# Last-stage weight slots of a decoder layer in two halves: one DMA, one split and one wait per half

**Profiler page.** The page is one execution under the profiler, slowest core; times in us unless marked ns, Lnnn a source line. Parts: engine busy times, 40 slices in busy tenths (PEclk is TensorE's granted clock), DMA queues, the critical chain, the costliest instruction groups (busy, mean ns, idle before and its releaser), DMA issues.

```text
span 702.8 us, 11427 instructions; the slowest of 8 cores (689.8 to 702.8 us)
## 1 busy us (share of the span) xinstructions
PE 665.3 (95%) x4504; PEld 627.8 (89%) x4504; DVE 503.7 (72%) x714; ACT 393.7 (56%) x608; POOL 102.6 (15%) x104
## 2 busy tenths in 40 slices
PE   2999979999999999999999999999998998999785
PEld 2999969999999999999999999999997876887664
DVE  3867896766765766676576667657678899986685
ACT  4645654463555455455545545554566876866563
POOL 1210140014004101500410150041011100000000
PEclk9999998999999999999999999999999999999999
DMA  8922323003401400230141033013479899999993
GB/s 239 315 82 71 90 55 96 32 6 87 150 1 45 137 31 3 88 121 2 41 140 32 1 88 123 1 41 111 146 228 313 266 268 304 292 286 305 270 307 98
DMA packets 25781, 93.38 MB, mean 133 GB/s; under 512 B 4720, under 2 KB 9840, under 8 KB 20224
## 3 DMA queue, kind: packets, MB, share of 16 engines
q1 hardware_dynamic: 25728, 92.65, 43.9%
HBM read 87.85 MB, written 0.52 MB: 126 GB/s over the span
## 4 chain that ended last, share of the span: by engine, by line
PE 69%; issue 21%; DVE 4%; DMA 3%; ACT 1%; SPq 0%; POOL 0%; POOLq 0%; ACTq 0%
PE banks L547 9%; PE banks L546 9%; PE banks L548 8%; PE banks L526 8%; PE banks L525 8%; PE banks L527 8%; PE banks L604 3%; PE banks L627 2%; PE banks L585 2%; PE banks L586 2%; DMA x_rows<-in_norm_mix_g 1%; DMA w_raw<-in_w_units 1%; DVE w_lo L981 1%; PE banks L471 1%; DVE k_stack L999 1%
## 5 line engine op out<-in xcount | busy, mean ns | idle before, releaser
L546 PE MATMUL banks<-w_lo,hn_hi 128*128 128x256 f32 (+1 forms) x520 | 147.0, 283 | 0.5 <-DVE w_lo L981 0.5
L547 PE MATMUL banks<-w_hi,hn_lo 128*128 128x256 f32 (+1 forms) x520 | 146.4, 282 | 0.0
L548 PE MATMUL banks<-w_hi,hn_hi 128*128 128x256 f32 (+1 forms) x520 | 146.4, 281 | 0.0
L525 PE MATMUL banks<-hn_hi,w_lo 128*128 128x344 f32 (+1 forms) x384 | 125.4, 327 | 0.0
L526 PE MATMUL banks<-hn_lo,w_hi 128*128 128x344 f32 (+1 forms) x384 | 124.0, 323 | 0.0
L527 PE MATMUL banks<-hn_hi,w_hi 128*128 128x344 f32 (+1 forms) x384 | 123.6, 322 | 0.0
L546 PEld LDWEIGHTS banks<-w_lo,hn_hi 128*128 128x128 f32 (+1 forms) x520 | 97.1, 187 | 1.2 <-issue 0.9
L548 PEld LDWEIGHTS banks<-w_hi,hn_hi 128*128 128x128 f32 (+1 forms) x520 | 97.4, 187 | 0.3
L547 PEld LDWEIGHTS banks<-w_hi,hn_lo 128*128 128x128 f32 (+1 forms) x520 | 97.1, 187 | 0.2
L981 DVE TENSOR_TENSOR w_lo<-w_raw,w_hi 128x1024 fp32r<-128x1024 f32 x58 | 72.6, 1254 | 10.9 <-ACT w_hi L680 10.5
L525 PEld LDWEIGHTS banks<-hn_hi,w_lo 128*128 128x128 f32 x384 | 72.8, 190 | 0.0
(11 more groups left out here) (222 smaller groups left out, 1445.3 us busy)
## 6 DMA issues: line engine op xcount, KB each, us to landing
hn_raw<-in_w_rows SPq DMA_DIRECT2D x31, 1024.0 KB, 11.2
w_raw<-in_w_units SPq DMA_DIRECT2D x58, 512.0 KB, 5.4
f_raw<-in_w_rows SPq DMA_DIRECT2D x10, 1024.0 KB, 9.9
att<-in_x SPq DMA_DIRECT2D x6, 512.0 KB, 11.9
rope<-rope SPq DMA_DIRECT2D x64, 43.0 KB, 1.9
first_raw<-in_w_rows SPq DMA_DIRECT2D x2, 1024.0 KB, 7.8
rope<-in_w_units SPq DMA_DIRECT2D x3, 512.0 KB, 6.2
mask<-in_w_units SPq DMA_DIRECT2D x3, 512.0 KB, 5.8
```

The source lines that it names most:

```text
L525: pe.matmul(out, lo(slot, k, P), x_hi, start=(k == 0), stop=False)
L546: pe.matmul(out, x_hi, lo(slot, k % 4, 2 * P), start=(k == 0), stop=False)
L547: pe.matmul(out, x_lo, hi(slot, k % 4, 2 * P), start=False, stop=False)
L548: mm = pe.matmul(out, x_hi, hi(slot, k % 4, 2 * P), start=False, stop=(k == KT - 1))
```

**Old kernel.**

| what | value |
|---|---|
| time, median of 3 runs | 702.5 us (698.98 to 709.57) |
| profiled execution, its time | 704.67 us |
| its span (first to last instruction, slowest core) | 702.8 us |
| spans of the 8 cores | 689.8 to 702.8 us |
| PE busy | 665.3 us (95%) |
| DVE busy | 503.7 us (72%) |
| ACT busy | 393.7 us (56%) |
| bytes moved by the core's DMA | 93.38 MB |

**Reference program.**

```python
hn = rmsnorm(h, norm_mix_g[layer])
proj = hn @ w_in[layer]
qa, ka, va, qb, kb, vb, ga, gb = jnp.split(proj, split_idx, axis=-1)
# differential attention (8 heads) -> oa, stick-breaking attention (16 heads) -> ob
...
ua = oa @ w_out_a[layer]
ub = ob @ w_out_b[layer]
merged = jax.nn.sigmoid(ga) * ua + jax.nn.sigmoid(gb) * ub
h = h + merged @ w_out[layer]
hm = rmsnorm(h, norm_mlp_g[layer])
h = h + jnp.square(jax.nn.relu(hm @ w_up[layer])) @ w_down[layer]
...
h = rmsnorm(h, norm_final_g)
return h[:, N_META:]
```

**Modification.** A slot of the last stage is loaded by two DMAs of eight 128-column blocks each, on the same semaphore, which therefore counts to 32 per slot. ACT still waits for the whole slot (32), then makes the high part by two instructions of 1024 columns; DVE makes the low part by two, each behind its own half of the high part. TensorE waits for the first half before its first six matmuls of a slot and for the second half before the other six. Slots 0 and 1, which are split in the stage before, are split whole as they were. The last slot keeps its two DMAs on two semaphores, each awaited by its own half.

```diff
     def loaded(self, n):
-        return self.sem(n), 16 if n < 2 else 16 * ((n - 2) // RAW2 + 1)
+        return self.sem(n), 32 if n < 2 else 32 * ((n - 2) // RAW2 + 1)
+
+    def load(self, sp, n, a):
+
+        for part in range(2):
+            k = slice(8 * part, 8 * part + 8)
+            sp.dma_start(self.place(n)[:, k, :], self.weights(n, a)[:, k, :]).then_inc(self.sem(n), 16)
...
-            sp.dma_start(rows.place(n), rows.weights(n, a)).then_inc(rows.sem(n), 16)
+            rows.load(sp, n, a)
...
+    def parts_done(n, part):
+
+        return 2 + 2 * (n - 2) + part + 1 if n >= 2 else n + 1
+
     def split_done(n):
 
-        return w_lo_done, n + 1
+        return w_lo_done, parts_done(n, 1)
...
-            pe.wait_ge(w_lo_done, slot + 1 + (slot == N - 1 and tiles4[0] > 0))
+            for_part = {0: 0, 2: 1}[tiles4[0]] if len(tiles4) == 2 else 0
+            pe.wait_ge(w_lo_done, parts_done(slot, for_part))
...
             for k in tiles4:
+                if k == 2 and len(tiles4) == 4 and slot >= 2:
+                    pe.wait_ge(w_lo_done, parts_done(slot, 1))
...
-            if n == N - 1:
-                for part in range(2):
+            for part in range(2):
+                if n == N - 1:
                     act.wait_ge(last_loaded[part], 16)
-                    act.activation(tiles_of(n, part)[0], tiles_of(n, part)[2], ACT.Copy).then_inc(w_hi_done, 1)
-                return
-            act.activation(high_part(n), rows.place(n), ACT.Copy).then_inc(w_hi_done, 1)
+                act.activation(tiles_of(n, part)[0], tiles_of(n, part)[2], ACT.Copy).then_inc(w_hi_done, 1)
...
-            if n == N - 1:
-                for part in range(2):
-                    dve.wait_ge(w_hi_done, n + 1 + part)
-                    dve.tensor_tensor(tiles_of(n, part)[1], tiles_of(n, part)[2], tiles_of(n, part)[0], ALU.subtract).then_inc(w_lo_done, 1)
-                return
-            dve.wait_ge(w_hi_done, n + 1)
-            dve.tensor_tensor(low_part(n), rows.place(n), high_part(n), ALU.subtract).then_inc(w_lo_done, 1)
+            for part in range(2):
+                dve.wait_ge(w_hi_done, parts_done(n, part))
+                dve.tensor_tensor(tiles_of(n, part)[1], tiles_of(n, part)[2], tiles_of(n, part)[0], ALU.subtract).then_inc(w_lo_done, 1)
```

**Outcome.** Run time went up by 3.0%.

The changed kernel took 721.86 us (median of 4 runs, 719.81 to 724.33), the kernel before 702.36 us beside it: a ratio of 1.0296 with a 95% interval of 1.0242 to 1.0349. Between the medians it became slower by 19.5 us, and by the ratio by 3.0%.

What follows compares the result with a forecast made beforehand. The prediction took weight transfers to bound the last stage. At most 2.7 us gained on PE's end, less about 1 us of DVE delay, gave about -1.7 us: 701 us, range 693 to 711 us.

Steps and rivals of the forecast that it cites:

- What bounds the stage: Last stage: weight transfers set the pace, DMA share 1.02 at 600-620 us and 0.98 at 660-680 us.
- The change moves the same bytes: Last-stage weight loads: bytes unchanged, the last half still beginning on ACT at 688.85 us.
- the final sum: Whole kernel: -2.7 us on PE's end plus about 1 us of DVE delay, about -1.7 us.
- The way to the other side: Last-stage transfers: twice as many, half the size, 5% slower over 130 us, 6.5 us, 709 us; slower by over 2%: 0.10.
- The gain on latency: PE's waits for low parts, last stage: most of 5.4 us recoverable, at most 2.7 us by PE's end.
- The added cost on ACT and DVE: About 42 slots: some 6 us more on DVE, 8 us on ACT; DVE delay may push PE about 1 us.

**Why the prediction was wrong.**

The prediction said 701 us, 1.7 us faster, in a range of 693 to 711 us; measured were 721.86 us beside 702.36 us.

**What bounds the stage: right.** It said that the weight transfers set the pace of the last stage, from a DMA share of 0.98 to 1.02 there. They do: in the changed kernel the last half slot lands 18.2 us later and the span is 17.3 us longer.

**"The change moves the same bytes": true, and the step that failed.** From it the prediction took the end of the transfers, 688.85 us, as fixed, both in the gain of 2.7 us and in the final sum, where a slower transfer rate has no term. The end moved to 707.05 us. The main cause is the packets. A whole slot was read from HBM in 8 KB packets although its SBUF buffer has gaps. Half a slot, taken as a slice of its blocks, is read in 512 B packets, as short as the pieces that are written. The transfer rate (mean of the 8 cores, 570 to 670 us) fell from 298 to 260 GB/s, which over 37.75 MB is an estimated 18.6 us. With one load of 1 MB a slot but reads of 512 B with unused bytes between them, the kernel took 724.46 us, a ratio of 1.0353, and with the same short reads without unused bytes 726.70 us, a ratio of 1.0297. So short reads alone, with no load divided, give a loss of the size of the change's.

The parts can be estimated. All 43 slots read in 512 B packets cost 3.5%; 31 of 43, as in the changed kernel, are 2.5%. Dividing only the other 12, whose buffers have no gaps, cost 0.75%. That makes 3.3%, against 3.0% measured. How much of the 2.5% is the length of a packet and how much the way in which the short reads lie in HBM is not separated: with the same packets as the changed kernel, but each half contiguous in HBM, the rate was 268 GB/s and the ratio 1.0189.

**The way to the other side: the right place, the wrong mechanism and size.** It said that twice as many transfers of half the size might move 5% fewer bytes per second, 709 us. The rate fell by 12.8%. It was not the number of transfers: with the packets held at 512 B, one load a slot and two loads a slot both moved 256 GB/s. The 5% came from no row. The kernel before could have warned, as it already loads its last slot by such halves. This is its DMA view from 682 to 690 us, in which the last slot lands:

```profile
DMA packets 2293, 2.02 MB, mean 252 GB/s; under 512 B 64, under 2 KB 2112, under 8 KB 2240
```

Of these packets 2,112 - 64 = 2,048 have 512 B or more and less than 2 KB: 128 partitions x 16 blocks of 512 B.

**The gain on latency: found in the waits, not in the time.** It said that halved splits would recover up to 2.7 us, most of PE's 5.4 us of waits for low parts. The waits did go. In the profiled executions, from 560 us on, they were 0.5 to 5.4 us a core before, mean 3.1, and with whole loads and halved splits 0.0 to 2.2 us, mean 0.4. The 5.4 us were the longest of the eight cores. PE's waits for low parts on core 0 before (us in total, times, longest):

```profile
PE banks L1517 <- DVE f_lo L1626: 5.0, 6, 2.0
PE banks L1517 <- DVE k_stack L1626: 0.4, 1, 0.4
```

With whole loads and halved splits, on core 4, where they are longest:

```profile
PE banks L1528 <- DVE k_stack L1631: 1.1, 2, 1.0
PE banks L1528 <- DVE f_lo L1631: 1.1, 2, 0.7
```

But with whole loads and halved splits the kernel took 700.27 us, ratio 1.0006 with an interval of 0.9976 to 1.0035, so a gain of 1.7 us (0.24%) can neither be shown nor ruled out; over the executions that enter this ratio the spans of all cores average 693.2 us against 693.5 us.

The 2.7 us themselves were sized too large. They rest on 6 matmuls (1.4 us) after the last half is split, so on an end 3.7 us after ACT begins that half. But PE was behind by more: on core 0 it ran the 24 matmuls of the last two slots from 689.47 to 695.25 us without a pause. The last matmul of the slots before had begun at 688.98 us, so the first of these begins after the last half has reached ACT at 688.85 us:

```profile
689.47 0.50 PE L1517 MATMUL banks<-f_lo,f_rt 128*128 128x512 f32 x1
```

From the last half on ACT to the end of the last matmul it was 6.8 us before (mean of 8 cores) and 6.0 us with whole loads and halved splits (mean of the six cores whose clock had not fallen), so some 0.7 us was gained there.

In the profiled execution with whole loads and half splits the slowest core was one whose granted TensorE clock had fallen. Core 2 of it, windows of 20 us:

```profile
600.00:620.00 20.00, 20.00 (x84) 16.72 (x83) 18.37 (x20) 14.41 (x18) 0.00 (x0) 0.81 1.00 309
620.00:640.00 20.00, 20.00 (x80) 16.67 (x79) 16.96 (x17) 14.68 (x17) 0.00 (x0) 0.81 0.98 285
```

There PE is busy throughout at a granted clock of 0.81 and starts 80 to 84 matmuls in 20 us, where core 0 of the kernel before started 93 at 1.00. In the 20 us ahead of it the clock was 1.00 and PE was busy for 18.08 us. PE of this core never waits for low parts, and it ends at 701.7 us, while six others end at 687 to 697 us. This does not explain the missing gain in general: in eight of the ten executions of this kernel no core's mean clock was under 0.989.

**The added cost on ACT and DVE: sizes right, effect nil.** The halves measured 1.05 us on ACT and 1.22 us on DVE, as forecast. Without the divided loads they did not move the time measurably.

**What stays open.** Dividing only the 12 slots with gapless buffers took 706.41 us, ratio 1.0075. Whether these 5 us are the cost of 4 KB packets in place of 8 KB, of the division, or of reading half of each row at a time was not separated; at 512 B packets the division had no cost in the rate, at 8 KB it was not tried. It is also open why halves that are contiguous in HBM, with the same packets, gained 8 GB/s and took 714.57 us.

**What to carry to other kernels.**

Before a load is divided, look at the packets and not only at the bytes. A DMA can read in long runs what it writes in short ones, and a slice of the same load can lose that, here 8 KB to 512 B and 13% of the rate in a stage bounded by transfers. If only the work behind the load is to start earlier, divide the work and leave the load whole, and check first on how many cores the wait is long, and how much work the waiting engine still has queued behind it.

**What the runs showed of the hardware.**

The cost of a packet is small and adds up. With all weight slots in 512 B packets the 8 cores moved 256 GB/s each, against 298 with 8 KB, 14% less, at a DMA share of 0.954 against 0.99. So the share shows the smaller part of it: it fell by 4%, while the rate per full share fell from 298 / 0.99 = 301 to 256.3 / 0.954 = 269 GB/s, 11%. The Trainium skill, page "DMA: Bandwidth & Descriptors", section "Why small descriptors are slow (HBM only)", gives some 3 extra cycles for each packet beside its 32-byte beats. An estimate from that figure is 19 cycles for the 16 beats of 512 B and 259 for the 256 beats of 8 KB, a rate 15% lower. The 14% measured here, or 11% at a full share, agree roughly.

The Trainium skill, page "DMA: Bandwidth & Descriptors", section "Measured (HBM→SBUF, 128 partitions, SWDGE, issued from GpSimd)", advises at least 1 MiB a DMA. These loads are issued from SyncE, and with the DMA engines kept busy (a share of 0.95 to 0.97) and 512 B packets this case shows no difference between 512 KB and 1 MB, 255.5 and 256.3 GB/s. Dividing 12 of the 43 slots, with 4 KB packets in place of 8 KB, did go with a small loss, 290 against 298 GB/s, of which the cause is open.
